# Weight sums of a tile couple: two of the four moved from GpSimd to VectorE

## The chip, the cores and the metric

The kernel runs on one core of a Trainium2 chip. The metric is the device time of one execution in microseconds. The core's engines are TensorE (PE: matmuls; PEld: its weight loads), VectorE (DVE), ScalarE (ACT), GpSimd (POOL) and SyncE (SP), which issues the transfers here.

## The reference

One inference step of a two-layer hybrid encoder for 512 prompt rows and 8 x 16 sample rows, together T = 640 rows, in float32. Each layer has an attention part and a feed-forward part:

```python
h = rmsnorm(x, g_mix[l]); ...  # projections, two kinds of attention, gates, output projection
x = x + mixed @ w_out[l]
h = rmsnorm(x, g_ffn[l])
x = x + (jax.nn.silu(h @ w_gate[l]) * (h @ w_up[l])) @ w_down[l]
```

The model width is 1024 and the feed-forward width 2816. Only the products `h @ w_gate` and `h @ w_up` of the feed-forward part are touched by the change.

## The kernel before, in words

Every matmul is made of three: each operand is split into a high part (`_hi`, a rounded copy, made by ScalarE) and a low part (`_lo` = source minus high part, made by VectorE or GpSimd), and hi x hi, lo x hi and hi x lo are accumulated in PSUM. A matmul has 320 columns (half of the 640 rows).

In the feed-forward part 4 of the 22 tiles of gate and up are computed plainly (the lead, units `UNIT_FF`). The other 18 are *couples*: a tile of gate (or up) weights together with its partner. A couple is computed with seven products instead of eight, in the manner of Strassen and Winograd. The couple's weights are loaded into `raw[i % 2]` as four quarters of 128x512, a11 and a12 (unit 0), a21 and a22 (unit 1). Four sums of quarters are needed: S1 = a21 + a22, S2 = S1 - a11, S3 = a11 - a21, S4 = a12 - S2, held in `part_raw`. GpSimd makes all four in `sums(l, i)` (L717 to L730). In the trace they are `s_raw`.

The seven weight operands are A11, S2, A12, S3, S1, A22 and S4. For each, ScalarE makes the high part in `part_high` (L787; `s_hi` or `a_hi` in the trace) and then VectorE the low part in `part_low` (L1996; `s_lo` or `a_lo`). TensorE runs the product in `product` (L1599), twelve matmuls of 320 columns.

Everything runs in an order written out by hand, one queue for each engine, tied by semaphores. TensorE's order around couple i is A11(i), A22(i-1), S2(i), S4(i-1), A12(i), [a down pass at a turn], S3(i), S1(i). VectorE's order is that of `cycle(l, i, ...)`: low parts of S1(i) and A22(i), `u2` (L2006), low part of A11(i+1), `last_two(i-1)` (L2030), low part of S4(i), `times(i-1)` (L2039), `act_low(i-1)` (L2045), low part of S2(i+1), `u3(i)` (L2014), low part of A12(i+1), `c22(i)` (L2022), low part of S3(i+1). The named steps add the products up from PSUM. ScalarE's `cycle` interleaves `p1_copy` (L799), the high parts, `silu_second` (L811), `act_high` (L816) and `silu_first` (L806).

Waits that matter: product A22(i) waits until `u3(i)` is done, since it writes the same PSUM bank. `times` waits for `last_two` and for ScalarE's `silu_second`. `silu_first` waits for `act_low`. ScalarE's `part_high(i, o)` waits until the product that used this operand's buffer for the couple before is done. GpSimd's sum waits until the low part of the same sum of the couple before is made.

At couples 1, 5, 9 and 13 there is a *turn* (`turn_of`): a pass of the down product with eight output tiles (L1518), whose results VectorE adds to `xT` (L2333), and whose weights are split by ScalarE (L767) and GpSimd (L711). A last pass follows couple 17. The layer's start (`lead_pairs`) makes the operands of couple 0 while the lead tiles end. SyncE loads a couple in `load_pair` once `pair_converted` says that the buffer's last reader is done.

Of the kernel before, what the change touches and what calls it, by code (L numbers as in the profile page):

```python
# [30 lines left out]
ALU = mybir.AluOpType  # L31
# [3 lines left out]
P = 128  # L35
# [13 lines left out]
KD = D_MODEL // P  # L49
# [16 lines left out]
KH = KD // 2  # L66
# [130 lines left out]
def raw_of(i):  # L197

    return i % 2
# [74 lines left out]
def build(nc, io):  # L274
    with ExitStack() as ctx:
# [12 lines left out]
        def sem(name):  # L288
            return ctx.enter_context(nc.semaphore(name))
# [177 lines left out]
        s_lead_diag, s_lead_spread, s_lead_copied = sem("lead_diag_ready"), sem("lead_rstd_spread"), sem("lead_rstd_copied")  # L467
        s_norm, s_mixed = sem("normed_rows"), sem("mixed_rows")
        s_nhi, s_nlo = sem("norm_hi_ready"), sem("norm_lo_ready")
        s_sum, s_part_hi, s_part_lo = sem("weights_summed"), sem("weight_part_hi"), sem("weight_part_lo")  # L470
        pair_loaded = [[sem(f"pair_loaded{r}{n}") for n in range(2)] for r in range(2)]
        s_product = sem("product_done")
        s_p1, s_u2, s_u3, s_c22, s_last_two = sem("p1_copied"), sem("u2_ready"), sem("u3_ready"), sem("c22_ready"), sem("c21_c12_ready")
# [38 lines left out]
        def _(sp):  # L512
# [13 lines left out]

            def pair_converted(now, unit):

                sp.wait_ge(s_sum, 4 * now + (4 if unit == 0 else 3))
                sp.wait_ge(s_part_lo, max(OPERAND[now, A11], OPERAND[now, A12]) if unit == 0 else OPERAND[now, A22])  # L530

            def load_pair(l, i, unit):
# [161 lines left out]
        @block.gpsimd  # L694
        def _(pool):
            pool.memset(eps[:, :], EPS).then_inc(consts_made, 1)

            def lows(first, count):
                with pool.Fori(0, count // 2) as i:
                    for s in range(2):  # L700
                        pool.wait_ge(s_w_hi, i * 2 + (first + s + 1))
                        pool.wait_ge(w_started, i * 2 + (first + s))
                        pool.tensor_tensor(w_lo[:, s, :], w_raw[:, s, :], w_hi[:, s, :], ALU.subtract).then_inc(s_w_lo, 1)  # L703

            def low(n, cols=KD * P, tiles_done=None):
                pool.wait_ge(s_w_hi, n + 1)
                if tiles_done is None:
                    pool.wait_ge(w_started, n)
                else:
                    pool.wait_ge(acc_full, tiles_done)  # L710
                pool.tensor_tensor(w_lo[:, n % 2, 0:cols], w_raw[:, n % 2, 0:cols], w_hi[:, n % 2, 0:cols],  # L711
                                   ALU.subtract).then_inc(s_w_lo, 1)

            def sums(l, i):

                now = l * PAIRS + i
                if i == 0:  # L717
                    pool.wait_ge(s_nlo, nlo_count(l, 2, 4))
                src = raw[raw_of(i)]
                a11, a12 = src[:, 0, 0:KH * P], src[:, 0, KH * P:KD * P]  # L720
                a21, a22 = src[:, 1, 0:KH * P], src[:, 1, KH * P:KD * P]
                for u in range(2):
                    pool.wait_ge(pair_loaded[raw_of(i)][u], 16 * RAW_USE[now])
                for n, (o, x, y, op) in enumerate(((S1, a21, a22, ALU.add), (S2, part_raw[S1][:, :], a11, ALU.subtract),
                                                   (S3, a11, a21, ALU.subtract), (S4, a12, part_raw[S2][:, :], ALU.subtract))):
                    if now:
                        pool.wait_ge(s_part_lo, OPERAND[now - 1, o])
                    if now or n:
                        pool.wait_ge(s_sum, 4 * now + (n if n in (0, 1) else n - 1))
                    pool.tensor_tensor(part_raw[o][:, :], x, y, op).then_inc(s_sum, 1)  # L730

            for l in range(DEPTH):
                first = 2 if l == 0 else 0
                lows(l * UNITS + first, UNIT_FF + 2 - first)
                for n in range(2, 2 * FF_LEAD):
                    low(l * UNITS + (UNIT_FF + n))
                for i in range(PAIRS):
                    sums(l, i)
                    turn = turn_of(i) if i < PAIRS - 1 else len(FF_PASSES) - 1
                    if turn is not None:  # L740
                        for c in range(KD):
                            low(l * UNITS + UNIT_DOWN + KD * turn + c, FF_PASSES[turn] * P,
                                l * TILES + TILE_DOWN + KD * turn if c == 1 else None)

            pool.wait_ge(s_xg, KD)
            pool.wait_ge(spread_copied, 1)
            for n, k in enumerate(POOL_Y):
                pool.tensor_tensor(xT[:, k, :], xT[:, k, :], rstd[:, :], ALU.mult).then_inc(s_y_pool, 1)
# [3 lines left out]
        def _(act):  # L752
# [18 lines left out]
            def part_high(l, i, o):  # L771

                now = l * PAIRS + i
                made[0] += 1
                assert made[0] == OPERAND[now, o]
                if o in part_raw:
                    act.wait_ge(s_sum, 4 * now + 1 + (S1, S2, S3, S4).index(o))
                else:
                    unit = raw_part[o][0]
                    act.wait_ge(pair_loaded[raw_of(i)][unit], 16 * RAW_USE[now])  # L780
                if i > 0:
                    act.wait_ge(s_product, PRODUCT[now - 1, o])
                elif o == A11:
                    act.wait_ge(acc_full, l * TILES + TILE_FF)
                else:
                    act.wait_ge(acc_full, l * TILES + TILE_DOWN)
                act.activation(part_hi[o][:, :], part_source(i, o), ACT.Copy).then_inc(s_part_hi, 1)  # L787
# [1008 lines left out]
        def _(dve):  # L1796
# [194 lines left out]
            def part_low(l, i, o):  # L1991

                parts_made[0] += 1
                assert parts_made[0] == OPERAND[l * PAIRS + i, o]
                dve.wait_ge(s_part_hi, OPERAND[l * PAIRS + i, o])
                dve.tensor_tensor(part_lo[o][:, :], part_source(i, o), part_hi[o][:, :], ALU.subtract).then_inc(s_part_lo, 1)  # L1996

            def u2(l, i):

                now = l * PAIRS + i  # L2000
                if now >= 2:
                    dve.wait_ge(s_last_two, now - 1)
                dve.wait_ge(s_product, PRODUCT[now, S2])
                dve.wait_ge(s_p1, now + 1)
                p1 = half_p1[(i + 1) % 2]
                dve.tensor_tensor(p1[:, HALF:T], banks_bd[bank_set(i)][:, 0, :], p1[:, 0:HALF], ALU.add).then_inc(s_u2, 1)  # L2006
# [95 lines left out]
            def lead_scale(l, t):  # L2102

                dve.wait_ge(s_silu, l * FF_LEAD + (t + 1))
                then(chain, dve.tensor_tensor(two(half_p1[0][:, :]), two(half_p1[0][:, :]), psS[:, :, 0:HALF], ALU.mult))
# [11 lines left out]
            def lead_pairs(l):  # L2117

                norm(l, 0)
                lead_gate(l, 0)  # L2120
                mix_rows(l, 0)
                norm_low(l, 0)
                norm(l, 1)
                mixed_low(l, 0)
                lead_scale(l, 0)
                lead_up(l, 0)
                lead_low(l, 0)
                mix_rows(l, 1)
                norm_low(l, 1)
                lead_gate(l, 1)  # L2130
                norm(l, 2)
                mix_rows(l, 2)
                mixed_low(l, 1)
                norm_low(l, 2)
                lead_scale(l, 1)
                lead_up(l, 1)
                lead_low(l, 1)
                norm(l, 3)
                mix_rows(l, 3)
                mixed_low(l, 2)  # L2140
                norm_low(l, 3)
                lead_gate(l, 2)
                mixed_low(l, 3)
                part_low(l, 0, A11)
                lead_scale(l, 2)
                lead_up(l, 2)
                lead_low(l, 2)
                lead_gate(l, 3)
                lead_scale(l, 3)
                part_low(l, 0, S2)  # L2150
                part_low(l, 0, A12)
                part_low(l, 0, S3)
                lead_up(l, 3)
                part_low(l, 0, S1)
                u2(l, 0)
                lead_low(l, 3)
                part_low(l, 0, A22)
                part_low(l, 0, S4)

            def cycle(l, i, down_tile):  # L2160

                turn, last = turn_of(i), i == PAIRS - 1
                if i > 0:
                    part_low(l, i, S1)
                    part_low(l, i, A22)
                    u2(l, i)
                if turn is None and not last:
                    part_low(l, i + 1, A11)
                if i > 0:
                    last_two(l, i - 1)  # L2170
# [3 lines left out]
                if turn is not None:  # L2174
                    for c in range(KD):
                        down_tile(c, TILE_DOWN + KD * turn + c)
                        if c == KD - 2:
                            part_low(l, i + 1, A11)
                if not last:
                    part_low(l, i + 1, S2)  # L2180
                u3(l, i)
                if not last:
# [364 lines left out]
```

## Time and profile before

| | us |
|---|---|
| median of 3 runs | 1826.62 (1825.9 to 1828.09) |
| profiled execution, whole | 1825.76 |
| its span, first to last instruction | 1824.0 |
| TensorE busy in the span | 1771.6 |
| VectorE busy | 1046.9 |
| ScalarE busy | 704.1 |
| GpSimd busy | 616.0 |

Busy times are of instructions of the engine alone; a stretch in which an instruction is held up by something is busy time too. Times in the trace are counted from the start of the span. The couples of the first layer run from about 529 to 870 us, those of the second from about 1426 to 1770 us. In a name such as "couple 3" the number is i of the loop over `PAIRS`; a *cycle* is the stretch from one A22 product to the next.

### The profile page before, as it was taken

What the parts mean: (1) busy time and instruction counts of PE and PEld (TensorE: products, weight loads), DVE (VectorE), ACT (ScalarE), POOL (GpSimd) and SP (SyncE); (2) the same over time, 40 slices, a digit from 0 to 9 for tenths busy, and PEclk for the clock granted to TensorE, in tenths of its full rate; (3) what the DMA queues carried; (4) which work ended last, traced back from release to release, by engine and by line L of the source; (5) the groups of instructions that cost most, each with busy time, mean ns of one, the idle gap of its engine ahead of it and who ended that gap; (6) DMA issues with size and microseconds to landing.
All of it is one profiled execution on the core that took longest, in us unless ns stands there. A gap on an engine that the chain in (4) does not pass through costs nothing.

```text
span 1824.0 us, 31441 instructions
## 1 busy us (share of the span) xinstructions
PE 1771.6 (97%) x12122; PEld 1697.2 (93%) x12122; DVE 1046.9 (57%) x1590; ACT 704.1 (39%) x1401; POOL 616.0 (34%) x345
## 2 busy tenths in 40 slices
PE   7999999999999999999999999999999999999997
PEld 7988887999989999999999888789999999999997
DVE  5564455475773745647546444556758555647464
ACT  5254345313432433324432634443234333334243
POOL 1322321133344444534333233112332443534432
PEclk9999999999999999999999999999999999999999
DMA  5233523342123131321222234143321231321212
GB/s 166 87 113 109 145 76 99 129 166 72 66 75 99 59 104 53 104 86 62 68 92 70 76 124 130 64 136 129 137 77 62 78 104 51 104 81 64 98 53 87
DMA packets 63787, 171.24 MB, mean 94 GB/s; under 512 B 8120, under 2 KB 13912, under 8 KB 63512
## 3 DMA queue, kind: packets, MB, share of 16 engines
q1 hardware_dynamic: 62808, 167.73, 28.1%
q10 hardware_dynamic: 864, 1.97, 0.3%
q8 instruction: 73, 1.20, 0.3%
q14 instruction: 42, 0.34, 0.1%
HBM read 151.03 MB, written 19.43 MB: 93 GB/s over the span
## 4 chain that ended last, share of the span: by engine, by line
PE 84%; DVE 7%; ACT 4%; issue 2%; DMA 1%; POOL 1%; SPq 0%; POOLq 0%; DVEq 0%; ACTq 0%
PE acc L1518 36%; PE acc L1359 12%; PE acc L1599 11%; PE psU L1599 9%; PE psS L1599 3%; PE acc L1464 2%; PE psU L1310 1%; PE psU L1324 1%; DMA w_raw<-in_w 1%; PE acc L1289 1%; PE psU L1339 1%; PE acc L1554 1%; ACT w_hi L767 1%; POOL w_lo L703 1%; DVE four L2039 1%
## 5 line engine op out<-in xcount | busy, mean ns | idle before, releaser
L703 POOL TENSOR_TENSOR w_lo<-w_raw,w_hi 128x1024 fp32r<-128x1024 f32 x102 | 248.3, 2435 | 679.7 <-ACT w_hi L767 679.7
L767 ACT ACTIVATE w_hi<-w_raw 128x1024 fp32r<-128x1024 f32 (+2 forms) x194 | 174.0, 898 | 427.0 <-PE acc L1518 386.3
L711 POOL TENSOR_TENSOR w_lo<-w_raw,w_hi 128x512 fp32r<-128x512 f32 (+2 forms) x92 | 143.0, 1555 | 330.4 <-ACT w_hi L767 330.4
L2333 DVE TENSOR_TENSOR xT<-acc,xT 128x640 f32<-128x640 f32 x88 | 72.6, 825 | 199.4 <-PE acc L1518 197.1
L730 POOL TENSOR_TENSOR s_raw<-w_raw 128x512 f32<-128x512 f32 x72 | 106.2, 1475 | 158.5 <-DVE s_lo L1996 110.4
L1518 PE MATMUL acc<-act_hi,w_hi 128*128 128x320 f32 x654 | 149.9, 310 | 4.9 <-DVE act_lo L2045 4.8
L1518 PE MATMUL acc<-act_lo,w_hi 128*128 128x320 f32 x654 | 148.9, 308 | 0.0
L1518 PE MATMUL acc<-act_hi,w_lo 128*128 128x320 f32 x654 | 148.8, 308 | 0.0
L787 ACT ACTIVATE s_hi<-s_raw 128x512 fp32r<-128x512 f32 x144 | 90.2, 627 | 147.7 <-POOL s_raw L730 55.0
L1359 PE MATMUL acc<-h_hi,w_hi 128*128 128x320 f32 x512 | 139.0, 353 | 1.5 <-DVE gate L1976 1.2
L1996 DVE TENSOR_TENSOR s_lo<-s_raw,s_hi 128x512 fp32r<-128x512 f32 x144 | 112.1, 793 | 47.9 <-ACT s_hi L787 47.2
L1996 DVE TENSOR_TENSOR a_lo<-w_raw,a_hi 128x512 fp32r<-128x512 f32 x108 | 120.3, 1114 | 23.2 <-ACT a_hi L787 22.9
L1518 PE MATMUL acc<-h_hi,w_hi 128*128 128x320 f32 x512 | 120.2, 316 | 8.3 <-DVE half_p L2110 5.6
L1518 PE MATMUL acc<-h_hi,w_lo 128*128 128x320 f32 x512 | 117.8, 312 | 0.0
L1518 PE MATMUL acc<-h_lo,w_hi 128*128 128x320 f32 x512 | 117.8, 312 | 0.0
L1359 PE MATMUL acc<-h_hi,w_lo 128*128 128x320 f32 x512 | 116.5, 309 | 0.0
L1359 PE MATMUL acc<-h_lo,w_hi 128*128 128x320 f32 x512 | 116.4, 308 | 0.0
L1518 PEld LDWEIGHTS acc<-act_hi,w_hi 128*128 128x128 f32 x654 | 108.9, 188 | 7.5 <-DVE act_lo L2045 6.9
L1518 PEld LDWEIGHTS acc<-act_lo,w_hi 128*128 128x128 f32 x654 | 109.3, 188 | 0.0
L1518 PEld LDWEIGHTS acc<-act_hi,w_lo 128*128 128x128 f32 x654 | 109.3, 188 | 0.0
L969 ACT ACTIVATE pT<-psU 128x256 f32<-128x256 f32 (+6 forms) x128 | 50.3, 406 | 149.6 <-PE psU L1310 87.5
L1359 PEld LDWEIGHTS acc<-h_hi,w_hi 128*128 128x128 f32 x512 | 84.8, 188 | 23.9 <-issue 13.1
(347 smaller groups left out, 4695.8 us busy)
## 6 DMA issues: line engine op xcount, KB each, us to landing
w_raw<-in_w SPq DMA_DIRECT2D x116, 512.0 KB, 3.5
w_raw<-in_w_pairs SPq DMA_DIRECT2D x72, 512.0 KB, 3.4
w_raw<-in_w SPq DMA_DIRECT2D x48, 256.0 KB, 2.6
gates<-gate SPq DMA_DIRECT2D x32, 320.0 KB, 2.2
tmp<-gates SPq DMA_DIRECT2D x32, 320.0 KB, 3.2
w_raw<-in_w SPq DMA_DIRECT2D x32, 320.0 KB, 2.7
cb_t<-in_cb_t SPq DMA_DIRECT2D x16, 256.0 KB, 3.0
cb_v<-in_cb_v SPq DMA_DIRECT2D x16, 256.0 KB, 2.8
```

What stands on the lines that cost most here:

```text
L703: pool.tensor_tensor(w_lo[:, s, :], w_raw[:, s, :], w_hi[:, s, :], ALU.subtract).then_inc(s_w_lo, 1)
L711: pool.tensor_tensor(w_lo[:, n % 2, 0:cols], w_raw[:, n % 2, 0:cols], w_hi[:, n % 2, 0:cols], ALU.subtract).then_inc(s_w_lo, 1)
L730: pool.tensor_tensor(part_raw[o][:, :], x, y, op).then_inc(s_sum, 1)
L767: act.activation(w_hi[:, slot, 0:cols], w_raw[:, slot, 0:cols], ACT.Copy).then_inc(s_w_hi, 1)
L787: act.activation(part_hi[o][:, :], part_source(i, o), ACT.Copy).then_inc(s_part_hi, 1)
L969: last = act.activation(pT[0:rows, j % 2, cols], psT[0:rows, cols], ACT.Copy)
L1359: last = pe.matmul(acc[:, gate_acc(g), half, 0:HALF], w, x[:, k, half * HALF:(half + 1) * HALF], start=s0, stop=s1)
L1464: last = pe.matmul(acc[:, s, half, 0:HALF], w[:, s, k * P:(k + 1) * P], x[:, k, half * HALF:(half + 1) * HALF], start=s0, stop=s1)
L1518: last = pe.matmul(acc[:, m % 2, half, 0:HALF], w, x[:, half * HALF:(half + 1) * HALF], start=s0, stop=s1)
L1599: last = pe.matmul(out, w, x[:, k, cols], start=fresh and s0, stop=s1, skip_group_check=True)
L1996: dve.tensor_tensor(part_lo[o][:, :], part_source(i, o), part_hi[o][:, :], ALU.subtract).then_inc(s_part_lo, 1)
L2333: then(evac, dve.tensor_tensor(two(xT[:, c, :]), acc2(m), two(xT[:, c, :]), ALU.add), alone=g is None and c == KD - 1)
```

## The change

S1 and S2 stay with GpSimd. S3 and S4 are made by VectorE, by a new function `difference(l, i, o)`, and counted by a new semaphore `s_diff`; `s_sum` now counts two sums per couple. In VectorE's `cycle`, `difference(i+1, S3)` stands ahead of the low part of A11(i+1), and `difference(i+1, S4)` ahead of the low part of S2(i+1). At a turn both stand behind the eighth output tile. At the layer's start `difference(0, S3)` stands behind `lead_scale(3)` and `difference(0, S4)` behind the low part of S2. The waits in `pair_converted`, `sums` and `part_high` follow the new counts.

```diff
--- before.py
+++ after.py
@@ -467,7 +467,7 @@
         s_lead_diag, s_lead_spread, s_lead_copied = sem("lead_diag_ready"), sem("lead_rstd_spread"), sem("lead_rstd_copied")
         s_norm, s_mixed = sem("normed_rows"), sem("mixed_rows")
         s_nhi, s_nlo = sem("norm_hi_ready"), sem("norm_lo_ready")
-        s_sum, s_part_hi, s_part_lo = sem("weights_summed"), sem("weight_part_hi"), sem("weight_part_lo")
+        s_sum, s_diff, s_part_hi, s_part_lo = sem("weights_summed"), sem("weights_summed_dve"), sem("weight_part_hi"), sem("weight_part_lo")
         pair_loaded = [[sem(f"pair_loaded{r}{n}") for n in range(2)] for r in range(2)]
         s_product = sem("product_done")
         s_p1, s_u2, s_u3, s_c22, s_last_two = sem("p1_copied"), sem("u2_ready"), sem("u3_ready"), sem("c22_ready"), sem("c21_c12_ready")
@@ -526,7 +526,8 @@
 
             def pair_converted(now, unit):
 
-                sp.wait_ge(s_sum, 4 * now + (4 if unit == 0 else 3))
+                sp.wait_ge(s_sum, 2 * now + (2 if unit == 0 else 1))
+                sp.wait_ge(s_diff, 2 * now + (2 if unit == 0 else 1))
                 sp.wait_ge(s_part_lo, max(OPERAND[now, A11], OPERAND[now, A12]) if unit == 0 else OPERAND[now, A22])
 
             def load_pair(l, i, unit):
@@ -717,16 +718,17 @@
                 if i == 0:
                     pool.wait_ge(s_nlo, nlo_count(l, 2, 4))
                 src = raw[raw_of(i)]
-                a11, a12 = src[:, 0, 0:KH * P], src[:, 0, KH * P:KD * P]
+                a11 = src[:, 0, 0:KH * P]
                 a21, a22 = src[:, 1, 0:KH * P], src[:, 1, KH * P:KD * P]
                 for u in range(2):
                     pool.wait_ge(pair_loaded[raw_of(i)][u], 16 * RAW_USE[now])
-                for n, (o, x, y, op) in enumerate(((S1, a21, a22, ALU.add), (S2, part_raw[S1][:, :], a11, ALU.subtract),
-                                                   (S3, a11, a21, ALU.subtract), (S4, a12, part_raw[S2][:, :], ALU.subtract))):
+                for n, (o, x, y, op) in enumerate(((S1, a21, a22, ALU.add), (S2, part_raw[S1][:, :], a11, ALU.subtract))):
                     if now:
                         pool.wait_ge(s_part_lo, OPERAND[now - 1, o])
-                    if now or n:
-                        pool.wait_ge(s_sum, 4 * now + (n if n in (0, 1) else n - 1))
+                    if now and n:
+                        pool.wait_ge(s_diff, 2 * now)
+                    if n:
+                        pool.wait_ge(s_sum, 2 * now + 1)
                     pool.tensor_tensor(part_raw[o][:, :], x, y, op).then_inc(s_sum, 1)
 
             for l in range(DEPTH):
@@ -774,7 +776,7 @@
                 made[0] += 1
                 assert made[0] == OPERAND[now, o]
                 if o in part_raw:
-                    act.wait_ge(s_sum, 4 * now + 1 + (S1, S2, S3, S4).index(o))
+                    act.wait_ge(s_sum if o in (S1, S2) else s_diff, 2 * now + (1 if o in (S1, S3) else 2))
                 else:
                     unit = raw_part[o][0]
                     act.wait_ge(pair_loaded[raw_of(i)][unit], 16 * RAW_USE[now])
@@ -1995,6 +1997,22 @@
                 dve.wait_ge(s_part_hi, OPERAND[l * PAIRS + i, o])
                 dve.tensor_tensor(part_lo[o][:, :], part_source(i, o), part_hi[o][:, :], ALU.subtract).then_inc(s_part_lo, 1)
 
+            def difference(l, i, o):
+
+                now, src = l * PAIRS + i, raw[raw_of(i)]
+                for u in range(2):
+                    dve.wait_ge(pair_loaded[raw_of(i)][u], 16 * RAW_USE[now])
+                if now:
+                    dve.wait_ge(s_part_lo, OPERAND[now - 1, o])
+                if o == S3:
+                    if i == 0:
+                        dve.wait_ge(s_nlo, nlo_count(l, 2, 4))
+                    x, y = src[:, 0, 0:KH * P], src[:, 1, 0:KH * P]
+                else:
+                    dve.wait_ge(s_sum, 2 * now + 2)
+                    x, y = src[:, 0, KH * P:KD * P], part_raw[S2][:, :]
+                dve.tensor_tensor(part_raw[o][:, :], x, y, ALU.subtract).then_inc(s_diff, 1)
+
             def u2(l, i):
 
                 now = l * PAIRS + i
@@ -2147,7 +2165,9 @@
                 lead_low(l, 2)
                 lead_gate(l, 3)
                 lead_scale(l, 3)
+                difference(l, 0, S3)
                 part_low(l, 0, S2)
+                difference(l, 0, S4)
                 part_low(l, 0, A12)
                 part_low(l, 0, S3)
                 lead_up(l, 3)
@@ -2165,6 +2185,7 @@
                     part_low(l, i, A22)
                     u2(l, i)
                 if turn is None and not last:
+                    difference(l, i + 1, S3)
                     part_low(l, i + 1, A11)
                 if i > 0:
                     last_two(l, i - 1)
@@ -2176,7 +2197,10 @@
                         down_tile(c, TILE_DOWN + KD * turn + c)
                         if c == KD - 2:
                             part_low(l, i + 1, A11)
+                if turn is not None:
+                    difference(l, i + 1, S3)
                 if not last:
+                    difference(l, i + 1, S4)
                     part_low(l, i + 1, S2)
                 u3(l, i)
                 if not last:
```

## Rows read from the trace of the kernel before

**Rows 1.** The page, part 1: busy us (share of the span) and instructions.

```profile
PE 1771.6 (97%) x12122; PEld 1697.2 (93%) x12122; DVE 1046.9 (57%) x1590; ACT 704.1 (39%) x1401; POOL 616.0 (34%) x345
```

**Rows 2.** Waits of TensorE: who waited for whom, us in total, times, longest.

```profile
PE acc L1518 <- DVE half_p L2110: 5.6, 2, 2.8
PE acc L1518 <- DVE act_lo L2045: 4.8, 8, 0.7
...
PE psS L1599 <- DVE a_lo L1996: 1.3, 2, 0.7
```

**Rows 3.** Timeline of TensorE: start us, us, engine, line, operation, count [idle before <-releaser].

```profile
601.00 0.41 PE L1599 MATMUL acc<-t_hi,a_hi 128*128 128x320 f32 x1
601.25 0.31 PE L1599 MATMUL acc<-t_lo,a_hi 128*128 128x320 f32 x1
...
613.42 0.37 PE L1599 MATMUL psU<-t_hi,a_hi 128*128 128x320 f32 x1
```

**Rows 4.** Timeline of VectorE, the same cycle.

```profile
603.79 1.44 DVE L1996 TENSOR_TENSOR a_lo<-w_raw,a_hi 128x512 fp32r<-128x512 f32 x1 [0.64 <-ACT a_hi L787]
...
605.54 1.38 DVE L1996 TENSOR_TENSOR a_lo<-w_raw,a_hi 128x512 fp32r<-128x512 f32 x1
606.84 0.81 DVE L2030 TENSOR_TENSOR four<-acc,half_p 128x640 f32<-128x640 f32 x1
607.58 1.05 DVE L1996 TENSOR_TENSOR s_lo<-s_raw,s_hi 128x512 fp32r<-128x512 f32 x1
608.56 0.81 DVE L2039 TENSOR_TENSOR four<-four 128x640 f32<-128x640 f32 x1
610.24 0.97 DVE L2045 TENSOR_TENSOR act_lo<-four,act_hi 128x640 fp32r<-128x640 f32 x1 [0.88 <-ACT act_hi L816]
612.23 0.69 DVE L1996 TENSOR_TENSOR s_lo<-s_raw,s_hi 128x512 fp32r<-128x512 f32 x1 [1.02 <-ACT s_hi L787]
612.84 0.48 DVE L2014 TENSOR_TENSOR four<-psU,half_p 128x320 f32<-128x320 f32 x1
```

**Rows 5.** Timeline of GpSimd, the same cycle.

```profile
603.38 1.29 POOL L730 TENSOR_TENSOR s_raw<-w_raw 128x512 f32<-128x512 f32 x1 [5.45 <-DVE s_lo L1996]
604.82 1.56 POOL L730 TENSOR_TENSOR s_raw<-s_raw,w_raw 128x512 f32<-128x512 f32 x1
606.32 1.76 POOL L730 TENSOR_TENSOR s_raw<-w_raw 128x512 f32<-128x512 f32 x1
608.71 1.81 POOL L730 TENSOR_TENSOR s_raw<-w_raw,s_raw 128x512 f32<-128x512 f32 x1 [0.63 <-DVE s_lo L1996]
```

**Rows 6.** Timeline of ScalarE, the same cycle.

```profile
607.69 0.47 ACT L811 ACTIVATE four<-four 128x320 f32<-128x320 f32 x1 [0.42 <-DVE four L2030]
...
611.24 0.44 ACT L806 ACTIVATE four<-psS 128x320 f32<-128x320 f32 x1 [1.10 <-DVE act_lo L2045]
611.58 0.62 ACT L787 ACTIVATE s_hi<-s_raw 128x512 fp32r<-128x512 f32 x1
```

**Rows 7.** Timelines of VectorE and TensorE, first cycle behind the second turn.

```profile
678.99 0.48 DVE L2014 TENSOR_TENSOR four<-acc,half_p 128x320 f32<-128x320 f32 x1
...
679.67 0.31 PE L1599 MATMUL acc<-t_hi,a_hi 128*128 128x320 f32 x1
```

**Rows 8.** Timelines of VectorE, GpSimd and TensorE at the first layer's start.

```profile
529.78 0.69 DVE L1996 TENSOR_TENSOR s_lo<-s_raw,s_hi 128x512 fp32r<-128x512 f32 x1 [4.59 <-ACT s_hi L787]
...
534.92 1.78 DVE L1996 TENSOR_TENSOR s_lo<-s_raw,s_hi 128x512 fp32r<-128x512 f32 x1
536.62 1.80 DVE L1996 TENSOR_TENSOR a_lo<-w_raw,a_hi 128x512 fp32r<-128x512 f32 x1
...
534.34 1.81 POOL L730 TENSOR_TENSOR s_raw<-w_raw 128x512 f32<-128x512 f32 x1 [6.77 <-DMA w_raw<-in_w_pairs]
...
538.48 0.42 PE L1599 MATMUL psS<-b_hi,a_hi 128*128 128x320 f32 x1 [0.64 <-DVE a_lo L1996]
```

**Rows 9.** Busy us (x instructions) of each engine and granted clock, 505 to 510 us.

```profile
core 0: us, PE busy (x) PEld busy (x) DVE busy (x) ACT busy (x) POOL busy (x), PEclk, DMA share, GB/s
...
505.00:510.00 5.00, 4.63 (x21) 4.66 (x22) 4.06 (x5) 2.89 (x4) 2.39 (x1) 0.66 0.00 0
```

## The prediction

> **What bounds the kernel now.** I read the busy shares first. TensorE is busy 97% of the span [rows 1], so a change made on VectorE and GpSimd can gain only what TensorE still waits, and costs only what it newly waits. Next come TensorE's waits [rows 2]. The weight couples have one of their own: 1.3 us for VectorE's `a_lo`, in two waits, once per layer. The 4.8 us for `act_lo` (eight waits) come from the turns, where no sum is made or moved.
>
> That list leaves out gaps of a tenth of a microsecond, so I looked at the matmuls one by one [rows 3]. These are the first two matmuls of product A22(2) and the first of A22(3). Between the second (601.25) and the first of the next cycle (613.42) lie 83 matmuls in 12.17 us, 0.1466 each. A cycle of seven products, 84 matmuls, would need 12.32 us of TensorE alone, yet A22 starts 12.42 us after A22. At 601.00 the next matmul follows after 0.25 instead of 0.147. So something stands level with TensorE. The VectorE timeline of the same cycle shows it [rows 4]: `u3` (L2014) of couple 3 ends at 612.84 + 0.48 = 613.32, and A22(3), which waits on it because it overwrites the bank that `u3` reads, starts at 613.42. TensorE and one chain through VectorE and ScalarE are both the bound in these cycles. The chain starts when A22 of the couple before ends, lets ScalarE make `a_hi`, and then runs through VectorE's queue to `u3`.
>
> **Why the chain is that long.** An unhindered 128x512 `s_lo` lasts 0.69 and the next instruction starts 0.61 after it (612.23 to 612.84) [rows 4]. In the middle of the cycle the same work lasts 1.44, 1.38 and 1.05. Beside the GpSimd timeline [rows 5] the pattern is strict alternation. GpSimd's S1 runs 603.38 to 604.67; `a_lo` issued at 603.79 ends 0.56 after that, at 605.23. GpSimd's S2, issued at 604.82, lasts 1.56 instead of 1.29 and ends at 606.38; the second `a_lo` ends 0.54 after that. GpSimd's S3 ends at 608.08, and `s_lo` of S4 ends at 608.63. So two-input instructions with both inputs in SBUF on the two engines exclude each other; the instruction at 606.84, which reads PSUM, lasts its 0.81 beside a GpSimd sum.
>
> The Trainium skill says this too (SBUF — State Buffer, "SBUF: two separate sides": the pair of ports is locked for a whole instruction and the other engine blocks). Of moving work between these two engines, it says (Perfetto Trace Analysis, "Optimizing Scalar/DVE Operations") that it "might not help". Read as no effect, it gives the first rival's time.
>
> **The change in a steady cycle**, step by step on rows 4 to 6.
> - GpSimd loses S3 and S4 and keeps S1 and S2. Their waits are met as before, since S1's comes from `s_lo` of S1, which moves along with the chain. S1 and S2 still block the two slots up to 606.31.
> - `difference(S3)` goes ahead of the second `a_lo`. It takes over the blocked slot and ends where `a_lo` ended; `a_lo` follows 0.61 later. `last_two` starts at 607.45 (was 606.84): +0.61.
> - `s_lo` of S4 starts at 608.19. No GpSimd S3 blocks it now, so it gives back 1.05 - 0.69 = 0.36. VectorE would be ready at 608.80. But `times` also waits for ScalarE's silu, which follows `last_two` by 0.04 and takes 0.47 [rows 6], to about 608.77. With a tenth for the signal `times` starts near 608.90 (was 608.56): +0.34.
> - `act_low` was stretched to 0.97 by GpSimd's S4 and now takes 0.82. It ends near 611.40 (was 611.21): +0.19.
> - `difference(S4)` comes next. VectorE idles 1.02 there, waiting for ScalarE's silu and `s_hi` [rows 4, 6]; 0.61 fits, so it costs nothing. Without that idle time it would cost 0.61 a cycle.
> - `s_lo` of S2 and `u3` follow ScalarE, which follows `act_low`: `u3` ends +0.19 later.
>
> A22 waits for that, and the next cycle starts from A22's end, so the delay is not absorbed but paid in every cycle. Where the restart of 0.1 was not yet paid, it is paid now too. That gives 0.23 in a cycle whose chain stood level.
>
> How many cycles: 18 couples per layer. The `u3` of couples 0, 1, 5, 9, 13 isn't on this path: the first two stand at the start, and in turns eight output tiles lie between. That leaves 13 per layer, 26 in all. In the first cycle behind each turn the chain has some room: `u3` ended at 679.47 and A22 started at 679.67 [rows 7], 0.2 later. For those 8 cycles I take 0.08 each, for the other 18 the 0.23: 18 x 0.23 + 8 x 0.08 = 4.8 us.
>
> **The turns.** The two sums stand together there, after the last output tile. GpSimd's S3 and S4, which blocked VectorE at the same place, are gone, so VectorE's queue ends level; and `u3` is not needed until A11 of the next couple has run, two products later. Nothing.
>
> **The layer's start** [rows 8]. VectorE works without a break from 529.78. `difference(S4)` of couple 0 enters that queue: +0.61. (`difference(S3)` of couple 0 falls into the 4.59 idle before it.) The queue then meets GpSimd's S1 and S2 of couple 1, whose start at 534.34 is set by a DMA. By alternation `a_lo` of A22 ends near 536.7, `s_lo` of S4 near 538.5 (both used to be some 1.7 earlier). Then `difference(S3)` of couple 1 ends near 539.2, and `a_lo` of A11 near 539.8. Now GpSimd's S3 no longer blocks that last one, which lasted 1.80. It used to end at 538.42 and TensorE started at 538.48 after idling 0.64. So TensorE starts 1.3 to 1.4 later and idles about 2.0. A gap of 0.2 to 0.3 behind product A11, where `u3` of couple 0 came late, closes. Net 1.05 per layer, 2.1 for both (the second layer has the same wait [rows 2]).
>
> **DMA and memory.** No transfer is added. A couple's second half is loaded after `s_lo` and `a_lo` of the couple two before; of these `a_lo` stays the last, so the sums' new places don't delay a load. SyncE gets one more wait, met long before.
>
> **Sum.** 4.8 + 2.1 = 6.9. The profiled execution took 1825.76 (span 1824.0 and 1.8 around it); 1832.7 in its terms. It stands 0.86 under the median 1826.62, so I forecast **1833.5**. The difference that a measurement can tell from none is 0.2%, 3.7 us.
>
> **Bounds of the unknown.** VectorE has never made these sums here; the nearest rows are its own 128x512 instructions. Below: if the excluded pairs fall more kindly (say GpSimd's S2 starts after `difference(S3)`, or `times` doesn't wait for silu), a cycle costs 0 to 0.1. Above: both sums on the chain with nothing given back, 26 x 1.22 = 32 us, to 1858. I stay with the traced slots, because the alternation explains every stretched duration of the cycle to within a tenth.
>
> **Rivals.**
> 1. *Level in the steady cycle.* The release from GpSimd's S3 and S4 (0.36 + 0.15) and a luckier order pay for the inserted 0.61; only the start costs. +1 to +3.5 us, about 1829. For it: my +0.19 is the remainder of larger terms. Chance 0.24.
> 2. *Relief wins*: GpSimd's S1 and S2 also meet VectorE less often, so the chain shortens by over 0.1 and TensorE's waits for it vanish. At most 26 x 0.1 for the cycles and 2 x 0.8 for the starts, 4.2 us: 1822.4. Against it: in rows 5 GpSimd's S1 starts 0.41 ahead of VectorE's `a_lo`, and the change moves neither against the other. Chance 0.07; only its extreme is faster by more than 0.2%.
> 3. *The clock.* Ahead of this stage, a wait of 2.8 us for `half_p` [rows 2] is followed by a mean granted clock of 0.66 from 505 to 510 [rows 9]: some 3.4 us of it at 1.2 instead of 2.4 GHz, 5 x 0.34 = 1.7 us lost. The new 2.0 us wait may do the same in both layers: 1836.9. Against it: the 0.6 us wait of today [rows 8] is followed by no matmul slower than the 0.147 spacing seen elsewhere, and 2.0 lies between the two. Chance 0.13.
> 4. *VectorE becomes the bound*: `difference(S4)` misses the idle slot, or finds its input late. 0.8 a cycle, 26 x 0.8 + 2 = 23 us: 1849. Against it: S2 is ready at 606.4 and wanted at 611.3. Chance 0.07.
>
> The forecast itself has 0.49. **How the numbers follow.** Slower by over 0.2%: 0.49 less 0.04 for its mild edge, plus 0.13 and 0.07, 0.65. Faster: 0.02. The rest, 0.33, is the same. The range leaves out rival 2 and rival 4 and reaches from the low side of rival 1 (1828) to a little above rival 3 (1839).
>
> **What would show it.** In the profile after: `u3` every 12.6 us instead of 12.38; the first matmul of A22 with a gap of 0.3; `a_lo` of A11 in two forms, unblocked; TensorE waiting about 2.0 for `a_lo` at each layer's first couple; GpSimd's group of sums halved from 144 to 72 instructions. I am wrong if `u3` keeps its 12.38 (rival 1), if GpSimd's S1 no longer blocks `a_lo` (rival 2), or if VectorE has no idle time before `s_lo` of S2 (rival 4).

## The result, and the profile after

The changed kernel takes 1831.99 us (median of 15 runs) against 1827.06 us for the kernel before (15 runs). The ratio is 1.0023, with a 95% interval of 1.0016 to 1.003: slower by 2.9 to 5.5 us, about 5. Its times fall into two groups, 1827.4 to 1830.3 (5 runs) and 1831.3 to 1833.9 (10 runs). The median of the upper group is 1833.0, the forecast of 1833.5 to half a microsecond; why there is a lower one is the subject of the second half of the experiments. The profiled execution took 1828.09 and belongs to the lower group.

The page, its first two lines; busy times as in [rows 1]:

```profile
span 1825.9 us, 31444 instructions
...
PE 1773.8 (97%) x12122; PEld 1696.1 (93%) x12122; DVE 1063.6 (58%) x1662; ACT 702.7 (38%) x1401; POOL 497.7 (27%) x273
```

GpSimd is busy 118 us less (497.7 against 616.0) and VectorE only 17 us more: the 72 sums moved cost VectorE 66.7 us, but it is held up by GpSimd some 50 us less. The span is 1.9 us longer. The two together are busy 100 us less, and the kernel is slower. TensorE's waits, whose rows of before are [rows 2]:

```profile
PE acc L1520 <- DVE act_lo L2063: 4.8, 8, 0.7
PE psS L1601 <- DVE a_lo L1998: 3.2, 2, 1.7
...
PE acc L1520 <- DVE half_p L2128: 2.8, 1, 2.8
```

The waits for `a_lo` at the two layers' first couples grew from 1.3 to 3.2 us. The waits for `act_lo` at the turns are the same to the digit. One of the two 2.8 us waits for `half_p` is missing; that was not forecast. In the steady cycles TensorE's own timeline shows the change, against [rows 3]. These are the first two matmuls of A22(7) and the first of A22(8):

```profile
693.34 0.41 PE L1601 MATMUL psU<-t_hi,a_hi 128*128 128x320 f32 x1
693.59 0.31 PE L1601 MATMUL psU<-t_lo,a_hi 128*128 128x320 f32 x1
...
705.87 0.41 PE L1601 MATMUL acc<-t_hi,a_hi 128*128 128x320 f32 x1
```

A22 now follows A22 after 12.53 us where TensorE needs 12.32. Each start of A22 comes 0.25 after the matmul before it (0.10 of waiting), and the next one again 0.25 later. VectorE in this cycle, which answers to [rows 4]:

```profile
696.13 1.37 DVE L1998 TENSOR_TENSOR a_lo<-w_raw,a_hi 128x512 fp32r<-128x512 f32 x1 [0.64 <-ACT a_hi L789]
...
697.82 1.38 DVE L2014 TENSOR_TENSOR s_raw<-w_raw 128x512 f32<-128x512 f32 x1
699.12 0.68 DVE L1998 TENSOR_TENSOR a_lo<-w_raw,a_hi 128x512 fp32r<-128x512 f32 x1
699.72 0.81 DVE L2048 TENSOR_TENSOR four<-psU,half_p 128x640 f32<-128x640 f32 x1
700.46 0.68 DVE L1998 TENSOR_TENSOR s_lo<-s_raw,s_hi 128x512 fp32r<-128x512 f32 x1
701.17 0.83 DVE L2057 TENSOR_TENSOR four<-four 128x640 f32<-128x640 f32 x1
702.88 0.82 DVE L2063 TENSOR_TENSOR act_lo<-four,act_hi 128x640 fp32r<-128x640 f32 x1 [0.88 <-ACT act_hi L818]
703.62 0.68 DVE L2014 TENSOR_TENSOR s_raw<-w_raw,s_raw 128x512 f32<-128x512 f32 x1
704.72 0.69 DVE L1998 TENSOR_TENSOR s_lo<-s_raw,s_hi 128x512 fp32r<-128x512 f32 x1 [0.42 <-ACT s_hi L789]
705.33 0.48 DVE L2032 TENSOR_TENSOR four<-acc,half_p 128x320 f32<-128x320 f32 x1
```

and GpSimd, as in [rows 5]:

```profile
695.65 1.29 POOL L732 TENSOR_TENSOR s_raw<-w_raw 128x512 f32<-128x512 f32 x1 [9.54 <-DVE s_lo L1998]
697.12 1.53 POOL L732 TENSOR_TENSOR s_raw<-s_raw,w_raw 128x512 f32<-128x512 f32 x1 [0.17 <-POOL s_raw L732]
```

S1 still blocks the first `a_lo` (1.37). S2 now blocks `difference(S3)`, L2014 at 697.82 (1.38), in place of the second `a_lo`, which follows unhindered (0.68). `s_lo` of S4 takes 0.68 instead of 1.05 and `act_low` 0.82 instead of 0.97. `difference(S4)` at 703.62 stands in what was idle time; 0.42 of it is left. From the first `a_lo` to the start of `u3` (L2032) it was 9.05 us in [rows 4] and is 705.33 - 696.13 = 9.20 here.

### The profile page after: what moved, and what is told of

Same layout as the page of the kernel before. It is cut to its first block, busy times and chain, and to the rows that moved or that the text cites. A ratio compares the mean times of both kernels' runs of the same rounds, so it can differ in the third digit from the quotient of the medians.

```text
span 1825.9 us, 31444 instructions
## 1 busy us (share of the span) xinstructions
PE 1773.8 (97%) x12122; PEld 1696.1 (93%) x12122; DVE 1063.6 (58%) x1662; ACT 702.7 (38%) x1401; POOL 497.7 (27%) x273
## 4 chain that ended last, share of the span: by engine, by line
PE 87%; DVE 6%; ACT 3%; issue 2%; POOL 1%; DMA 0%; POOLq 0%; DVEq 0%; SPq 0%; ACTq 0%
PE acc L1520 37%; PE acc L1361 12%; PE acc L1601 11%; PE psU L1601 9%; PE psS L1601 3%; PE acc L1466 1%; PE psU L1312 1%; PE psU L1326 1%; PE acc L1291 1%; PE psU L1341 1%; ACT w_hi L769 1%; DVE four L2057 1%; PE psS L1291 1%; PE acc L1556 1%; POOL w_lo L704 1%
## 5 line engine op out<-in xcount | busy, mean ns | idle before, releaser
L732 POOL TENSOR_TENSOR s_raw<-w_raw 128x512 f32<-128x512 f32 x36 | 47.8, 1329 | 254.9 <-DVE s_lo L1998 202.4
L1998 DVE TENSOR_TENSOR s_lo<-s_raw,s_hi 128x512 fp32r<-128x512 f32 x144 | 98.5, 698 | 27.8 <-ACT s_hi L789 27.7
L1998 DVE TENSOR_TENSOR a_lo<-w_raw,a_hi 128x512 fp32r<-128x512 f32 x108 | 95.3, 883 | 24.5 <-ACT a_hi L789 24.2
L1361 PEld LDWEIGHTS acc<-h_hi,w_hi 128*128 128x128 f32 x512 | 84.8, 188 | 23.4 <-issue 12.6
```

Of the source, the lines that this page charges most:

```text
L1361: last = pe.matmul(acc[:, gate_acc(g), half, 0:HALF], w, x[:, k, half * HALF:(half + 1) * HALF], start=s0, stop=s1)
```

## Experiments

Two theories were set against each other. *Queue*: the loss comes from the place of `difference(S3)`, ahead of the low part of A11 in a chain that runs once around every cycle. *Load*: any sum moved to VectorE costs the same wherever it stands. A third, *toss*, came from comparing the traces of before and after in the lead tiles, and is explained below. The runs of the kernel before beside the first four experiments have a median of 1823.91 (29 runs), those beside the last three 1827.18 (11 runs). The times of most of these kernels fall into groups 4 to 5 us apart (see the toss), so a ratio holds a chance mix of groups; cycle lengths and waits come from the traces and are free of it. A table under "Combined" compares all traces.

### Only S4 on VectorE

```diff
-                for n, (o, x, y, op) in enumerate(((S1, ...), (S2, ...))):
+                for n, (o, x, y, op) in enumerate(((S1, ...), (S2, ...), (S3, a11, a21, ALU.subtract))):
...
-                    difference(l, i + 1, S3)
                     part_low(l, i + 1, A11)
```

The diff is shortened. At the turns and at the layer's start S3 goes back to GpSimd too, and the counts in the waits follow, as in each variant below.

> Only S4 is made by VectorE (in the idle slot ahead of the low part of S2); S3 stays with GpSimd. Theory 'queue' (the loss of the change comes from difference(S3) standing ahead of the low part of A11 in VectorE's queue, paid once a cycle): the steady cycles lose GpSimd's S4 from beside act_low (0.15 a cycle), u3 comes in time, TensorE's waits for it vanish (some -1.2 us), A22 every 12.32 us. At the layer's start the queue is 0.61 later and all three GpSimd sums of couple 1 still block it, so A11 there waits some 1.9 us longer, twice: +3.8. Sum about +2.6 us to before. Theory 'load' (any sum moved to VectorE costs the same wherever it stands): half of the change's steady loss, A22 every 12.45 us. In both, up to -4.5 us per layer where VectorE gets its low part in ahead of GpSimd's w_lo in the lead tiles (theory 'toss').

Measured: 1828.31 (12 runs), ratio 1.0017 (1.0005 to 1.0028), +3 us. All steady cycles take 12.31 us from A22 to A22: a sum on VectorE costs nothing in the idle slot, and TensorE's waits for `u3` are gone. The theory "load" fails here. What makes it slower than before is the start alone. TensorE's wait there:

```profile
PE psS L1603 <- DVE a_lo L2000: 4.1, 2, 2.1
```

2.8 us more than before, where 3.8 were expected. That is not all: in the second layer the wait of 2.1 us is followed by matmuls 0.27 us apart instead of 0.147. Two windows there, columns as in [rows 9]:

```profile
1430.00:1435.00 5.00, 2.88 (x16) 2.65 (x15) 5.00 (x6) 1.78 (x3) 2.98 (x2) 0.87 0.19 69
1435.00:1440.00 5.00, 5.00 (x30) 5.00 (x28) 2.68 (x6) 1.87 (x4) 0.00 (x0) 0.79 0.00 0
```

The granted clock is at its lower level for 3.4 us. Behind the first layer's wait of 2.0 us it stays at 1.00. TensorE's own start times give 1.2 us lost at the first start and 2.8 at the second, and 1.1 gained in the cycles: together the 3 us measured.

### Only S3 on VectorE

```diff
-                for n, (o, x, y, op) in enumerate(((S1, ...), (S2, ...))):
+                for n, (o, x, y, op) in enumerate(((S1, ...), (S2, ...), (S4, a12, part_raw[S2][:, :], ALU.subtract))):
...
-                    difference(l, i + 1, S4)
                     part_low(l, i + 1, S2)
```

> Only S3 is made by VectorE, ahead of the low part of A11; S4 stays with GpSimd. Theory 'queue': difference(S3) costs 0.61 of the chain, the release from GpSimd's S3 gives 0.27 back, and GpSimd's S4 now meets either times or act_low: at least +0.35 a cycle and up to +1.5. A22 every 12.7 us or more, in all +9 to +40 us to before; slower than the change with both sums moved. Theory 'load': less than the change, about +2.5 us, A22 every 12.45 us.

Measured: 1839.1 (6 runs), ratio 1.0075 (1.0058 to 1.0092), +14 us. The steady cycles take 12.66 to 12.69 us, and the first one behind a turn 12.47. So moving *one* sum costs almost three times what moving both does, but the cycles are only part of it: they cost 6.8 us by TensorE's start times, against 3.8 with the change. The two starts cost 5.5, against 1.4. There TensorE waits 2.3 and 2.4 us, each time with 3.4 us of the lower clock, matmuls 0.27 apart. For the cycles, `s_lo` of S4 and `act_low` show why:

```profile
702.38 0.67 DVE L1997 TENSOR_TENSOR s_lo<-s_raw,s_hi 128x512 fp32r<-128x512 f32 x1
...
704.80 0.96 DVE L2062 TENSOR_TENSOR act_lo<-four,act_hi 128x640 fp32r<-128x640 f32 x1 [0.88 <-ACT act_hi L817]
```

GpSimd, its S4:

```profile
703.13 1.94 POOL L731 TENSOR_TENSOR s_raw<-w_raw,s_raw 128x512 f32<-128x512 f32 x1 [2.56 <-DVE s_lo L1997]
```

GpSimd's S4 still waits for `s_lo` of S4, runs into `times` and then holds `act_low` up to 0.96. The inserted 0.61 stands in the chain, and only S3's half of the relief is given back.

### The change with difference(S3) behind u3

```diff
-                    difference(l, i + 1, S3)
                     part_low(l, i + 1, A11)
...
                 u3(l, i)
                 if not last:
+                    difference(l, i + 1, S3)
                     part_low(l, i + 1, A12)
```

The same is done at the turns; `difference(S3)` of couple 0 stays where the change has it.

> As the change, but difference(S3) of the next couple stands behind u3 instead of ahead of the low part of A11 (in the turns too), difference(S4) where it is. Theory 'queue': the chain up to u3 loses 0.4 us (no GpSimd S3 and S4, silu earlier) and gains nothing; TensorE no longer waits for u3 in steady cycles, A22 every 12.32 us. -1.2 us in the cycles and about +0.6 at the starts: about -0.6 us to before, some 5 less than the change. Theory 'load': as the change, +5, A22 every 12.53 us.

Measured: 1825.88 (12 runs), ratio 1.0001 (0.9989 to 1.0013). Every steady cycle takes 12.31 or 12.32 us. Both sums are on VectorE as in the change; only the place of one differs, and the loss is gone. VectorE in the cycle that was shown above:

```profile
696.47 1.38 DVE L1998 TENSOR_TENSOR a_lo<-w_raw,a_hi 128x512 fp32r<-128x512 f32 x1
697.78 0.81 DVE L2048 TENSOR_TENSOR four<-psU,half_p 128x640 f32<-128x640 f32 x1
698.51 0.67 DVE L1998 TENSOR_TENSOR s_lo<-s_raw,s_hi 128x512 fp32r<-128x512 f32 x1
...
700.93 0.82 DVE L2063 TENSOR_TENSOR act_lo<-four,act_hi 128x640 fp32r<-128x640 f32 x1 [0.88 <-ACT act_hi L818]
...
703.39 0.48 DVE L2032 TENSOR_TENSOR four<-acc,half_p 128x320 f32<-128x320 f32 x1
```

The second `a_lo` is in the blocked slot again, `last_two` follows 1.31 behind its start, and nothing behind it is stretched. From the first `a_lo` (694.62) to `u3` it is now 8.77 us, 0.43 less than with the change. In the other cycles it is 8.52 to 9.02, as GpSimd's S1 comes earlier or later beside the first `a_lo`; even at 9.02 `u3` ends 0.13 ahead of A22. The starts' wait:

```profile
PE psS L1601 <- DVE a_lo L1998: 2.0, 2, 1.0
```

### The change with both differences of couple 0 in the idle time

```diff
                 difference(l, 0, S3)
-                part_low(l, 0, S2)
                 difference(l, 0, S4)
+                part_low(l, 0, S2)
```

> As the change, but at the layer's start both differences of couple 0 stand in VectorE's idle time ahead of the low part of S2. Theory 'queue': A11 of couple 1 starts 0.3 earlier than with the change, twice; the wait for a_lo is 1.3 instead of 1.6 us; steady cycles as the change, 12.53 us. About -0.6 us to the change. If the start's loss were due to difference(S4) of couple 0 alone, the wait would fall to 0.7, as before.

Measured: 1830.67 (12 runs), ratio 1.0026 (1.0013 to 1.0039). Steady cycles as with the change (12.53). The wait at the layers' starts:

```profile
PE psS L1601 <- DVE a_lo L1998: 2.5, 2, 1.3
```

2.5 us in two waits, 1.3 before, 3.2 with the change. So `difference(S4)` of couple 0 in VectorE's busy queue makes 0.7 of the added 1.9 us. `difference(S3)` of couple 1 ahead of `a_lo` of A11 makes the other 1.2: with it alone moved away (the variant above) the wait is 2.0, and with both moved ("Combined") 1.3 again. The 0.6 us expected is too little for the times to show; the waits show it.

### The toss in the lead tiles

The missing 2.8 us wait was the one thing in the profile after that nothing in the change explains. It belongs to the lead tiles, which the change doesn't touch. VectorE there, second layer, before and then after; the line is the same in the code (L2083 and L2101):

```profile
1379.64 0.82 DVE L2081 TENSOR_TENSOR t_lo<-mixed,t_hi 128x640 fp32r<-128x640 f32 x1
1380.38 3.04 DVE L2083 TENSOR_TENSOR t_lo<-mixed,t_hi 128x640 fp32r<-128x640 f32 x1
```

```profile
1382.80 0.82 DVE L2099 TENSOR_TENSOR t_lo<-mixed,t_hi 128x640 fp32r<-128x640 f32 x1
1383.53 0.82 DVE L2101 TENSOR_TENSOR t_lo<-mixed,t_hi 128x640 fp32r<-128x640 f32 x1
```

GpSimd's `w_lo` of a lead tile, before and then after:

```profile
1379.90 2.84 POOL L711 TENSOR_TENSOR w_lo<-w_raw,w_hi 128x1024 fp32r<-128x1024 f32 x1 [4.63 <-ACT w_hi L767]
```

```profile
1383.05 3.58 POOL L712 TENSOR_TENSOR w_lo<-w_raw,w_hi 128x1024 fp32r<-128x1024 f32 x1 [4.63 <-ACT w_hi L769]
```

In both, GpSimd's instruction is issued 0.25 to 0.26 after VectorE's first, which has both inputs in SBUF, and VectorE's second is issued 0.73 to 0.74 after its first. So both engines want to go when VectorE's first one ends. Before, GpSimd went, and VectorE's 0.82 became 3.04. After, VectorE went, and GpSimd's 2.84 became 3.58 (2.41 with nothing beside it). Nothing in the relative times to 0.01 us tells them apart. The six traces so far have twelve such places, with the same relative times in all. GpSimd goes first in ten. VectorE goes first in two, both in the second layer: in the trace of the change and in that of "only S4". Just these two profiled executions (1828.09 and 1825.45) belong to the lower group of their kernel. The delay of VectorE then grows in the following tiles to the 2.8 us wait of TensorE, behind which the granted clock dips. Two windows of before and one of after (the columns as in [rows 9]):

```profile
1400.00:1405.00 5.00, 2.21 (x13) 2.23 (x13) 4.06 (x6) 1.69 (x2) 0.55 (x1) 0.90 0.24 90
1405.00:1410.00 5.00, 5.00 (x29) 5.00 (x28) 4.90 (x8) 2.57 (x4) 1.83 (x1) 0.76 0.30 105
```

```profile
1405.00:1410.00 5.00, 4.83 (x33) 4.57 (x32) 5.00 (x5) 1.33 (x3) 1.84 (x1) 1.00 0.29 105
```

0.90 and 0.76 in these ten microseconds are 5 x 0.10 + 5 x 0.24 = 1.7 us lost, as in [rows 9]: 2.8 + 1.7 = 4.5 us per layer for one lost toss. (By TensorE's own start times it is 4.9: ahead of the second layer's lead it stands 3.15 us later in the trace after than in that before, and at the first couple 1.78 earlier.) If that is right, one swap on ScalarE in the lead should decide it, since GpSimd's instruction is released by ScalarE's high part of the same weights:

```diff
-                high(l, UNIT_FF + 3)
                 norm_high(l, 1)
+                high(l, UNIT_FF + 3)
```

> The kernel before with one thing swapped on ScalarE in the lead tiles: norm_high(1) ahead of the high part of the weight unit UNIT_FF + 3, so that GpSimd's w_lo of that unit is issued about 1.2 us later, behind VectorE's second low part of the mixed rows. Theory 'toss' (this low part takes 3.04 us where GpSimd gets in first and 0.82 where VectorE does; the first way ends in a TensorE wait of 2.8 us and a clock of 0.66 for 5 us, together 4.5 us per layer): VectorE is first in both layers, no 2.8 us wait, no dip of the clock, -9 us to before. Rival: the collision only moves on by one instruction and nothing is gained.

Measured, on the kernel before: 1817.75 (5 runs), ratio 0.9944 (0.993 to 0.9957), -9.4 us. VectorE's second low part (L2083) and GpSimd's `w_lo` in the first layer:

```profile
482.74 0.82 DVE L2083 TENSOR_TENSOR t_lo<-mixed,t_hi 128x640 fp32r<-128x640 f32 x1
```

```profile
483.88 2.41 POOL L711 TENSOR_TENSOR w_lo<-w_raw,w_hi 128x1024 fp32r<-128x1024 f32 x1 [6.26 <-ACT w_hi L767]
```

GpSimd comes 0.3 after VectorE is done, and the clock is 1.00 there. TensorE no longer waits for `half_p` L2110 at all. Its wait for `a_lo`:

```profile
PE psS L1599 <- DVE a_lo L1996: 2.5, 2, 1.7
```

It grew from 1.3 to 2.5: at the first layer's start GpSimd's S1 of couple 1, which a DMA releases, was issued at 529.28, 0.01 us ahead of VectorE's `a_lo`, and went first; before, it came 0.03 behind. That cost 1.0. It is a second toss of another kind, since here the order of issue differs. In each layer TensorE gains 4.8 us up to the first couple, so one toss won in each accounts for the swap's gain.

> The change with the same swap. Theory 'toss': the two groups of times of the changed kernel (about 1828 and 1832.7) become one, some 5.5 us above the swapped kernel before (the change's cost without the toss), so about -3.5 us to before. Rival: the two groups have another cause and remain.

Measured: 1821.87 (7 runs, 1820.7 to 1823.2), ratio 0.9974 (0.9962 to 0.9985). One group instead of two. The difference to the swapped kernel before is 4.1 us, without overlap of the runs. It is less than the 5.5 expected; up to 1.0 of that can be the second toss, which in the profiled executions only the swapped kernel before met. The two traces agree: 4.1 us apart over the couples, 5.1 without that toss. The steady cycles are 12.53 as in the change.

The theory also reads the runs of the kernel before beside the first four experiments. They stand in groups of their own, 14 of 29 from 1820.6 to 1822.6 and the rest from 1823.9 to 1830. Read this way, 1821.9 (the median of the 14) is one toss won, 1827 none, and 1817.75 with the swap is both. Only the traces show it directly: for the times without a trace it is a reading, not shown.

### Combined

The change with `difference(S3)` behind `u3`, both differences of couple 0 in the idle time, and the swap.

> The change with difference(S3) behind u3, both differences of couple 0 in the idle time, and the swap of the lead tiles. Theory 'queue' with 'toss': as the swapped kernel before, less the waits for u3 (1.2 us), less or plus 0.5 at the starts: about -10 us to before, the fastest of all. Theory 'load': some 4 to 5 us above the swapped kernel before.

Measured: 1816.14 (5 runs), ratio 0.9936 (0.9922 to 0.9949), -11.0 us: faster than both kernels. The page:

```profile
span 1813.8 us, 31444 instructions
...
PE 1767.1 (97%) x12122; PEld 1694.3 (93%) x12122; DVE 1060.4 (58%) x1662; ACT 703.3 (39%) x1401; POOL 497.3 (27%) x273
```

All cycles take 12.31, the start waits are 1.3 again, and none of the 2.8 us waits for `half_p` is left. Most of the gain is the swap's; against the swapped kernel before it is 1.6 us, and the intervals of the two ratios overlap.

The table compares TensorE's start times, matmul for matmul, with those in the trace of the kernel before: *starts* is from A11(0) to A22(1), *cycles* from A22(1) to A22(17), turns included, both layers added up, in us.

| kernel | starts | cycles | together |
|---|---|---|---|
| the change | +1.4 | +3.8 | +5.2 |
| only S4 on VectorE | +4.0 | -1.1 | +3.0 |
| only S3 on VectorE | +5.5 | +6.8 | +12.3 |
| S3 behind `u3` | +0.2 | -0.9 | -0.7 |
| couple 0 in the idle time | +0.5 | +3.8 | +4.3 |
| before, swapped | +1.1 | 0.0 | +1.1 |
| the change, swapped | +1.4 | +3.8 | +5.2 |
| combined | -0.7 | -1.0 | -1.7 |

## Why the prediction was right, point by point

- *What bounds.* TensorE and one chain through VectorE and ScalarE stand level in the steady cycles. Right, and shown: taking the inserted 0.61 out of the chain (S3 late) brings the cycle to TensorE's own 12.32, at the same load of VectorE.
- *The steady cycle.* Forecast +0.19 for the chain and 0.23 with the restart; measured 9.20 - 9.05 = 0.15 and 12.53 against 12.31 to 12.42 before, 0.19 in the mean. The 0.04 between them: GpSimd's S1 starts 0.48 ahead of `a_lo` instead of 0.41, so it is off sooner, and `last_two` moves by 0.54 rather than 0.61. The forecast held that neither would move against the other. The 12.6 us named as a sign started from the cycle read in [rows 3], whose 12.42 is the longest of all.
- *The number of cycles.* This term was mis-sized. I counted 26. Couple 17 makes no sums for a next couple, so its `u3` has no difference ahead of it: its A22 follows after 10.67 instead of 10.61, nearly nothing. And the first cycle behind a turn took 12.33, so its room of 0.2 covered the 0.15 whole, where 0.08 was forecast. The 16 others at 0.19 give 3.1 us; one cycle took 12.87, see the end, for 0.3 more. With 0.1 for the last cycles and 0.2 for the turns that is the 3.8 of the table, where the sum said 4.8.
- *The layer's start.* Forecast 1.3 to 1.4 later for A11 and 1.05 net. TensorE's idle time ahead of it grew from 0.6 to 1.6 us, twice: +1.9 of 2.7 forecast. The alternation came as told, VectorE first and GpSimd second [rows 8]:

```profile
534.72 1.66 DVE L1998 TENSOR_TENSOR a_lo<-w_raw,a_hi 128x512 fp32r<-128x512 f32 x1
536.31 1.80 DVE L1998 TENSOR_TENSOR s_lo<-s_raw,s_hi 128x512 fp32r<-128x512 f32 x1
538.02 0.68 DVE L2014 TENSOR_TENSOR s_raw<-w_raw 128x512 f32<-128x512 f32 x1
538.63 0.68 DVE L1998 TENSOR_TENSOR a_lo<-w_raw,a_hi 128x512 fp32r<-128x512 f32 x1
```

```profile
534.19 1.64 POOL L732 TENSOR_TENSOR s_raw<-w_raw 128x512 f32<-128x512 f32 x1 [9.23 <-DMA w_raw<-in_w_pairs]
536.00 1.54 POOL L732 TENSOR_TENSOR s_raw<-s_raw,w_raw 128x512 f32<-128x512 f32 x1 [0.17 <-POOL s_raw L732]
```

but 0.3 to 0.4 tighter; 0.18 of that is VectorE's whole queue, which begins at 529.60 instead of 529.78, and the rest is not accounted for. The gap at A22(0), 0.21 and a restart of 0.10, closed as forecast. Net 1.9 - 0.6 = 1.3 for both layers instead of 2.1 (1.4 in the table).
- *Turns.* Next to nothing, as forecast: the same 4.8 us of `act_lo`, `u3` in time, and 0.2 us over the six cycles with a turn that the table counts.
- *Sum.* 3.8 + 1.4 = 5.2 in the traces; 4.1 between the two swapped kernels, 4.9 between the medians. The forecast was 6.9, 1.7 too much, with the right sign and mechanism. It hit the upper group because its reference execution, too, had lost the toss in both layers; that it did so to half a microsecond is luck. The span grew by 1.9 only, since in the trace after the second layer's toss was won (4.9 us), while the clock fell ahead of the end of the last pass and not behind it, for 1.5 us more. Before, then after:

```profile
1810.00:1815.00 5.00, 2.98 (x14) 1.92 (x13) 2.63 (x5) 1.51 (x3) 0.00 (x0) 1.00 0.00 0
```

```profile
1810.00:1815.00 5.00, 3.56 (x17) 2.85 (x18) 1.02 (x2) 1.43 (x3) 0.00 (x0) 0.75 0.00 0
```

- *Rivals.* The first (level in the cycle) is excluded by 12.53. The fourth, VectorE as the bound, did not come: 0.42 of idle time is left ahead of `s_lo` of S2. The second did not come either, though a kernel that puts `difference(S3)` elsewhere gets its effect. The third forecast that a 2.0 us wait might dip the clock. The waits became 1.6 and 1.7, and no dip followed them; but its mechanism is real and was near. In the variants with one sum moved, the same wait grew to 2.1, 2.3 and 2.4 us and had a dip each time; one of 2.0 had none. The 2.8 us wait has one each time.
- The "might not help" of the Trainium skill (Perfetto Trace Analysis, "Optimizing Scalar/DVE Operations") turned out too mild here: by the slot, the exchange takes 0.9 to 1.1 us off the cycles or puts 3.8 to 6.8 on. Its figure for two-input work on GpSimd, 1.96 times VectorE's time (GPSIMD Engine Reference, "3.1 Elementwise — side-by-side cycle accounting"), is near this case's 1.29 against 0.68.

## What to carry to other kernels

Where two engines lock each other out, count an instruction by the slot that it stands in: in idle time, or behind the last step that the loop waits for, it is free; ahead of a step of the loop's chain it is paid once a cycle. Taking a slot that was blocked anyway does not make it free, since what stood there moves back by one instruction. Moving half of a pair of sums can be worse than moving both or none (+14 for S3 alone, +5 for both, 0 for both with S3 late), so look at who is late next before splitting, and at whether a wait grows enough to bring the clock down. And when times come in groups, compare two traces at the place where a wait is missing; the cause may lie far from the change and be worth more than it.

## What the runs showed of the hardware that I had not expected

- When GpSimd waits for an instruction of VectorE to end, and VectorE's next two-input instruction is ready by then, either may go first, with the same relative times to 0.01 us (GpSimd in ten of twelve places, VectorE in two). GpSimd had waited for 0.5 us and still was second in those two. The Trainium skill says that whichever starts first gets the pair for the whole instruction (SBUF — State Buffer, "SBUF: two separate sides"); the traces agree, and show that waiting longer is no claim.
- One lost toss costs 4.5 us by its parts, 4.8 to 4.9 by TensorE's start times: VectorE is held up 2.2 us, and that ends, some 20 us later, in a 2.8 us wait of TensorE and in a clock at its lower level for 3.4 us.
- At the layers' starts and in the lead, TensorE's waits of 2.12, 2.29, 2.38 and 2.79 us each had 3.4 us at the lower of the two clock levels (1.2 instead of 2.4 GHz), beginning between 0.6 us ahead of the wait's end and 1.2 us behind it. Those of 2.03, 1.73 and less had none. At 0.27 us a matmul instead of 0.147 such a dip costs 1.4 to 1.7 us.
- A matmul behind a wait of even 0.1 us is followed by one 0.10 us late (0.22 to 0.26 instead of 0.147), in each restart of the couples' part at the full clock.
- One steady cycle, the third behind the first turn of the first layer, took 12.87 instead of 12.53 in the traces of the change, of the start variant and of the swapped change alike. GpSimd's S1 was issued 0.13 ahead of `a_lo` there, instead of 0.48, so that VectorE waited for it longer:

```profile
616.82 1.72 DVE L1998 TENSOR_TENSOR a_lo<-w_raw,a_hi 128x512 fp32r<-128x512 f32 x1 [0.65 <-ACT a_hi L789]
```

```profile
616.69 1.29 POOL L732 TENSOR_TENSOR s_raw<-w_raw 128x512 f32<-128x512 f32 x1 [9.89 <-DVE s_lo L1998]
```

Why GpSimd is late in just this cycle is open; no run was made for it.
